# Where the row factor of a pre-norm is applied in a two-layer encoder trunk on eight cores

## The chip, the cores and the metric

The kernel runs on one Trainium2 chip with all 8 cores, each on its own 128 rows of the sequence (with 64 rows of halo before them), with no exchange between cores. The metric is the device time in microseconds of the slowest core. Shorter is better. A change of less than about 2% can't be told from none by the verdicts used here.

## The reference, cut to what matters

Two layers: a gMLP mixer (A), a feed-forward block, windowed attention (B), a feed-forward block. Each of the four sub-layers f is wrapped as h = h + post_norm(f(pre_norm(h))). The widths are D = 1024, the FFN's hidden width 2816, float32 everywhere.

```python
def rms_norm(x, g):
    y = xf * lax.rsqrt(jnp.mean(xf * xf, axis=-1, keepdims=True) + EPS)
    return y * g

def swiglu(hn, w_gate_up, w_down):
    gate, up = jnp.split(hn @ w_gate_up, 2, axis=-1)
    return (jax.nn.silu(gate) * up) @ w_down
...
kv = rms_norm(h, kv_norm) @ w_kv            # k is turned by rope, v is used as it is
q = apply_rope(rms_norm(h, norm_mix_pre[1]) @ w_q, cos, sin)
...
h = h + rms_norm(mix, norm_mix_post[layer])
h = h + rms_norm(swiglu(rms_norm(h, norm_ffn_pre[layer]), ...), norm_ffn_post[layer])
```

The factor rsqrt(mean(h*h) + EPS) is one number per row of h. It may be multiplied in before a projection (to the rows that enter it) or after (to the rows that come out of it).

## The kernel before, in words

Every weight streams from memory once, in 100 units of 1 MB (`weights`, 128x2048 float32). SyncE's queue loads unit i into a buffer `raw`; ScalarE's `hi(i)` rounds it to a reduced float format in `WH[i % 4]`; VectorE's `lo(i)` writes the remainder raw - WH into `WL[i % 4]` and so frees `raw`. `hi(i)` waits until TensorE has finished unit i - 4, whose buffer it overwrites. Activations are split the same way: TensorE transposes 128 columns at a time into PSUM (`norm_transposes`), ScalarE rounds the result (`xt_hi`), VectorE writes the remainder (`xt_lo`), both into `XS` (`XQ` for the queries). One projection is then three matmul passes per tile: high part with WH, low part with WH, high part with WL. TensorE works through "slabs" of 512 output columns, two units each. In the gMLP and the first FFN a slab has passes for the core's own rows (`slab_own`, line 525) and for the halo (`slab_halo`, line 532); in the attention and the second FFN own rows alone.

Each engine's program is written out by hand, in order, and engines wait for one another on counting semaphores. Nothing is reordered: an instruction that waits holds up all behind it.

Between two sub-layers stands a junction, `norm(n)` for n = 1, 2 (after the gMLP, after the first FFN), and the same steps written out for n = 3 (after the attention). It has these steps for a tile t, "h" for halo and "o" for own rows:

- ScalarE squares the sub-layer's result y and sums each row (`square_halo`, `square_own`, line 915, in two halves), GpSimd makes the row factor of the post-norm (`y_stat`), VectorE multiplies y by the gain row (`gain_own`) and adds the scaled result to h (`residual`, line 1168).
- ScalarE squares the new h and sums each row (`square_h`, lines 895 and 902), GpSimd makes the row factor of the pre-norm, `h_rstd` (`h_stat`, lines 476, 481, 484).
- VectorE computes h x h_rstd x gain (`normed`, line 1134). TensorE transposes that (line 623), and `xt_hi`, `xt_lo` follow.

The halo goes first: its steps run while TensorE still does the last four units of the own rows, and its transposes stand inside the last of these. While the own rows go through their steps, TensorE has halo passes to do: at junction 1 those of slab S_G0 and half of S_G0 + 1, at junction 2 those of the key and value projection. At junction 3 there is no halo; TensorE runs 40 transposes of the identity that nobody reads (`keep_warm(0, WARM_NORM)`). Among the steps of a junction stand conversions of the next weights: `hi(u)` to `hi(u + 3)` on ScalarE, `lo(u)` to `lo(u + 3)` on VectorE, where u is the first unit of the next sub-layer (U_G0 at junction 1, U_KV at junction 2, whose next units are the queries' U_Q, U_Q + 1). ScalarE's order at junctions 1 and 2 is, in the code:

```python
                hi(u)
                square_h(n, "h")
                hi(u + 1)
                xt_hi(n, "h", 0)
                square_own(n, 0)
                square_own(n, 1)
                hi(u + 2)
                square_h(n, "o")
```

In the FFN, ScalarE applies silu to the gate half of a slab (`silu`, `halo_silu`), VectorE multiplies it by the up half out of PSUM, and TensorE transposes the product. In the attention VectorE turns keys and queries with the tables `rope_o`, `rope_h`, and copies the values into `vz_own`, `vz_halo`.

Of the kernel before, what the change touches and what calls it, by code (L numbers as in the profile page):

```python
# [105 lines left out]
WARM_NORM = 40  # L106
# [44 lines left out]
def build_trunk(nc, x_own, x_halo, weights, gains, b_twice, b_below, b_sign, ln_gb, ws_own, ws_halo, bs_own, bs_halo,  # L151
# [4 lines left out]
    def sb(name, shape, dtype=F32, at=None):  # L156
# [142 lines left out]
        sem(n) for n in ("kv_shifted", "kv_added", "k_prod", "k_rot", "k_tr", "k_copied", "v_placed")]  # L299
    q_prod, q_rot, q_tr, q_copied = [sem(n) for n in ("q_prod", "q_rot", "q_tr", "q_copied")]  # L300
# [63 lines left out]
    with nc.Block() as block:  # L364
# [155 lines left out]
        def _(pe):  # L520
# [356 lines left out]
        def _(act):  # L877
# [11 lines left out]
            def square_h(n, t):  # L889
                if t == "h":  # L890
                    if n == 0:
                        act.wait_ge(x_loaded[t], 16)
                    else:
                        act.wait_ge(h_new, Y_BEFORE[n, t] + 1)
                    nc.scalar.activation(xn_halo[:, :], h_halo[:, :], ACT.Square, accum_out=h_ssq[t][:, 0:1]).then_inc(h_sq, 1)
                    return
                for e, o in enumerate(own_halves(n) if n else range(2)):
                    if n == 0:
                        act.wait_ge(x_loaded[t], 16)
                    else:  # L900
                        act.wait_ge(h_new, Y_BEFORE[n, t] + e + 1)
                    nc.scalar.activation(xn_own[:, half_of(o)], h_own[:, half_of(o)], ACT.Square, accum_out=h_ssq[t][:, e:e + 1]).then_inc(h_sq, 1)  # L902
# [90 lines left out]
            def norm(n):  # L993
# [18 lines left out]
            def silu(layer, c):  # L1012
# [9 lines left out]
                nc.scalar.activation(u_own[c % 2][:, 0:256], ps[:, j % 2, 0:256], ACT.Silu).then_inc(act_own, 1)  # L1022
# [17 lines left out]
            def halo_silu(c):  # L1040
                act.wait_ge(ffn_added, c + 1)
                nc.scalar.activation(u_halo[c % 2][:, 0:256], u_halo[c % 2][:, 0:256], ACT.Silu).then_inc(act_halo, 1)
# [56 lines left out]
            square_h(3, "o")  # L1099
            for q in range(2):  # L1100
                xt_hi(3, "o", q)
            hi(U_G1 + 3)
# [5 lines left out]
        def _(dve):  # L1108
# [426 lines left out]
```

## Time and profile before

| | |
|---|---|
| two runs | 490.84 us and 529.43 us |
| profiled execution | 490.05 us, of which 488.2 us from the first to the last instruction of its slowest core |
| spans of the eight cores | 481.3 to 488.2 us |
| TensorE busy | 464.3 us, 95% of the span |
| VectorE, ScalarE, GpSimd busy | 347.6 us (71%), 276.9 us (57%), 28.3 us (6%) |
| weights moved | 112.52 MB, 230 GB/s over the span |

The upper of the two runs is one in which the cores of a die were granted a lower clock; 490.84 us is the one to compare with. All times below are of the slowest core, in us from the start of its span. In a row of the timeline stand the start, the duration, the engine, the line of the code, the operation, what it writes and reads, how many instructions of the kind are merged, and in brackets how long the engine had been idle before it and who ended that. PEld is TensorE's weight load, which runs beside the matmuls.

### The profile page before, as it was taken

The page shows a single profiled execution, that of the slowest core. Times are in us where ns is not written, and L with a number is a line of the kernel's source. Part 1 is how long each engine was busy: PE and PEld are TensorE (multiplying, and loading weights), DVE is VectorE, ACT ScalarE, POOL GpSimd, SP SyncE. Part 2 cuts the span into 40 slices and gives each one's busy share as a digit, 9 for nine tenths or more (in the row PEclk, how much of TensorE's full clock was granted, in tenths as well). Part 3 has the DMA queues.
Part 4 walks back from the last instruction along what each step waited for, and adds up shares of the span by engine and source line. Part 5 has one row for each costly group of instructions (what it writes and reads, how often), then busy time and mean ns, then how long its engine had stood idle before and what let it go on. Part 6 is the DMA issues. An engine that isn't in the chain of part 4 may idle for free.

```text
span 488.2 us, 5474 instructions; the slowest of 8 cores (481.3 to 488.2 us)
## 1 busy us (share of the span) xinstructions
PE 464.3 (95%) x2152; PEld 367.1 (75%) x2152; DVE 347.6 (71%) x354; ACT 276.9 (57%) x310; POOL 28.3 (6%) x54
## 2 busy tenths in 40 slices
PE   8999999999998999999999999979899899898994
PEld 6777776676886687888888888767677788676873
DVE  2788687876438767767666554679995796988865
ACT  5676652633346556565465533654884784777662
POOL 4013010000002200000000000210000100000000
PEclk9999999999999999999999999979999999999998
DMA  7999939977444489975666656206977199999981
GB/s 200 337 310 290 312 75 206 300 202 222 171 173 139 133 259 254 326 289 196 231 211 247 207 224 247 98 0 230 296 252 256 35 284 312 334 345 336 345 294 43
DMA packets 18231, 112.52 MB, mean 230 GB/s; under 512 B 2577, under 2 KB 2705, under 8 KB 5658
## 3 DMA queue, kind: packets, MB, share of 16 engines
q1 hardware_dynamic: 18190, 112.14, 71.7%
q8 instruction: 17, 0.28, 0.2%
q14 instruction: 8, 0.07, 0.1%
q10 hardware_dynamic: 16, 0.03, 0.0%
HBM read 111.64 MB, written 0.52 MB: 230 GB/s over the span
## 4 chain that ended last, share of the span: by engine, by line
PE 63%; DVE 14%; DMA 12%; ACT 5%; POOL 2%; issue 2%; POOLq 0%; DVEq 0%; ACTq 0%
PE ps L525 32%; PE ps L532 20%; DMA raw<-weights 12%; DVE WL L1114 7%; ACT WH L887 3%; PE ps L680 3%; PE ps L623 1%; PE ps L652 1%; PE ps L653 1%; PE ps L638 1%; PE ps L651 1%; PE ps L640 1%; DVE XS L1140 1%; PE ps L688 1%; ACT xn_own L902 1%
## 5 line engine op out<-in xcount | busy, mean ns | idle before, releaser
L1114 DVE TENSOR_TENSOR WL<-raw,WH 128x2048 fp32r<-128x2048 f32 x98 | 223.3, 2288 | 75.7 <-ACT WH L887 75.7
L887 ACT ACTIVATE WH<-raw 128x2048 fp32r<-128x2048 f32 x98 | 187.3, 1914 | 94.1 <-PE ps L525 52.5
L525 PE MATMUL ps<-WH,XS 128*128 128x512 f32 (+1 forms) x496 | 123.9, 391 | 0.2
L525 PEld LDWEIGHTS ps<-WH,XS 128*128 128x128 f32 x496 | 92.2, 190 | 19.5 <-issue 0.6
L525 PE MATMUL ps<-WL,XS 128*128 128x512 f32 (+1 forms) x248 | 66.0, 388 | 0.0
L525 PE MATMUL ps<-WH,HS 128*128 128x512 f32 x240 | 59.6, 390 | 0.0
L525 PEld LDWEIGHTS ps<-WL,XS 128*128 128x128 f32 x248 | 46.6, 190 | 9.4
L525 PEld LDWEIGHTS ps<-WH,HS 128*128 128x128 f32 x240 | 44.8, 188 | 9.6 <-issue 0.4
L532 PE MATMUL ps<-WH,XS 128*128 128x512 f32 (+1 forms) x160 | 44.5, 400 | 1.6 <-DVE XS L1140 1.6
L532 PE MATMUL ps<-WL,XS 128*128 128x512 f32 (+1 forms) x160 | 42.1, 385 | 0.1
L532 PEld LDWEIGHTS ps<-WH,XS 128*128 128x128 f32 x160 | 27.9, 188 | 11.1 <-issue 3.6
L938 ACT ACTIVATE shift<-ps 64x512 f32<-64x512 f32 x19 | 11.3, 595 | 42.8 <-PE ps L525 42.8
L532 PEld LDWEIGHTS ps<-WL,XS 128*128 128x128 f32 x160 | 29.5, 188 | 6.4 <-DVE WL L1114 0.5
L525 PE MATMUL ps<-WL,HS 128*128 128x512 f32 x120 | 32.6, 393 | 0.2 <-DVE WL L1114 0.2
L525 PEld LDWEIGHTS ps<-WL,HS 128*128 128x128 f32 x120 | 22.2, 188 | 5.4 <-DVE WL L1114 0.8
L680 PE MATMUL ps<-ident 128*128 128x128 f32 x160 | 23.0, 310 | 1.6 <-POOL ident L457 1.6
L680 PEld LDWEIGHTS ps<-ident 128*128 128x128 f32 x160 | 21.4, 162 | 4.0 <-issue 2.1
L532 PE MATMUL ps<-WH,HS 128*128 128x512 f32 x76 | 21.0, 398 | 0.0
L532 PE MATMUL ps<-WL,HS 128*128 128x512 f32 x76 | 20.4, 390 | 0.0
L926 ACT ACTIVATE XS<-ps 128x512 fp32r<-128x512 f32 x11 | 6.5, 597 | 18.7 <-PE ps L623 18.6
L638 PE MATMUL ps<-ident,u_own 128*128 128x128 f32 x60 | 13.5, 275 | 3.8 <-DVE u_own L1312 3.2
L532 PEld LDWEIGHTS ps<-WL,HS 128*128 128x128 f32 x76 | 14.3, 188 | 3.1
(172 smaller groups left out, 412.7 us busy)
## 6 DMA issues: line engine op xcount, KB each, us to landing
raw<-weights SPq DMA_DIRECT2D x98, 1024.0 KB, 9.4
ln<-ln_gb SPq DMA_DIRECT2D x8, 256.0 KB, 15.7
g_post<-gains SPq DMA_DIRECT2D x4, 512.0 KB, 13.1
g_pre<-gains SPq DMA_DIRECT2D x3, 512.0 KB, 10.5
raw<-weights SPq DMA_DIRECT2D x2, 512.0 KB, 9.1
h_own<-x_own SPq DMA_DIRECT2D x1, 512.0 KB, 4.3
g_q<-gains SPq DMA_DIRECT2D x1, 512.0 KB, 14.0
y<-xn_own SPq DMA_DIRECT2D x2, 256.0 KB, 2.3
```

The lines of the kernel that those rows point to most:

```text
L525: mm = nc.tensor.matmul(dst, own_part(x, k, part), w[u % NW][:, slot * width:(slot + 1) * width], start=k == first, stop=k == last)
L532: mm = nc.tensor.matmul(dst, x[:, k, P:2 * P], w[u % NW][:, slot * width:(slot + 1) * width], start=k == first, stop=k == last)
L623: mm = nc.tensor.transpose(view[:, i, :], src[0:r, k * P:(k + 1) * P], ident[0:r, 0:r])
L638: mm = nc.tensor.transpose(dst[:, 0:P], u_own[r][:, i * P:(i + 1) * P], ident[:, :])
L640: mm = nc.tensor.transpose(dst[:, P:2 * P], u_pad[r][:, i * P:(i + 1) * P], ident[:, :])
L651: nc.tensor.matmul(ps[:, MIX, c], ws_oo[:, g, :], v_own[:, w], start=True, stop=False)
L652: nc.tensor.matmul(ps[:, MIX, c], ws_h[:, g, 0:P], v_halo[:, w], start=False, stop=True)
L680: nc.tensor.transpose(ps[:, bank, 0:P], ident[:, :], ident[:, :])
L887: nc.scalar.activation(WH[i % NW][:, :], raw[r][:, :], ACT.Copy).then_inc(w_hi, 1)
L926: nc.scalar.activation(xs_part(n, t, ks, 0), view, ACT.Copy).then_inc(x_hi, 1)
L938: nc.scalar.activation(shift[e % 2][:, :], ps[HALO:P, 2 + j % 2, :], ACT.Copy).then_inc(shifted, 1)
L1114: nc.vector.tensor_tensor(WL[i % NW][:, :], raw[RAW[i][0]][:, :], f(WH[i % NW][:, :]), ALU.subtract).then_inc(w_lo, 1)
```

## The change

The row factor h_rstd of the pre-norms at junctions 1 to 3 no longer goes into the rows that are transposed. `normed` becomes `gained`, h x gain alone, and waits for the new h in place of h_rstd. The factor is applied later: as the scale of silu on the gate half, as a scalar factor in the multiplication by the up half, to the rope tables (so to keys and queries) and in the copies of the values. The first junction of the kernel (n = 0) is left as it was.

With it the order changes. `residual` and `gained` run half by half for the own rows (`new_own`). `square_h` writes its squares over `xn`, which TensorE now transposes at that time, so it waits for the transposes and stands after them; in `norm(n)` on ScalarE `xt_hi` of the halo moves ahead of it, and `hi(u + 1)`, `hi(u + 2)` both stand behind it and ahead of `square_own`. VectorE's `lo(u + 1)` stands behind the halo's `xt_lo` at both junctions. TensorE no longer does the first half of slab S_G0 + 1's halo passes ahead of the own transposes of junction 1. WARM_NORM goes from 40 to 24.

```diff
-WARM_NORM = 40
+WARM_NORM = 24
...
             slab_halo(S_G0, U_G0)
-            slab_halo(S_G0 + 1, U_G0 + 2, [0])
             norm_transposes(1, "o")
             slab_own(S_G0, U_G0, norm=(1, "o"))
-            slab_halo(S_G0 + 1, U_G0 + 2, [1])
-            slab_own(S_G0 + 1, U_G0 + 2)
+            slab(S_G0 + 1, U_G0 + 2)
...
                 hi(u)
+                xt_hi(n, "h", 0)
                 square_h(n, "h")
                 hi(u + 1)
-                xt_hi(n, "h", 0)
+                hi(u + 2)
                 square_own(n, 0)
                 square_own(n, 1)
-                hi(u + 2)
-                square_h(n, "o")
+                hi(u + 3)
                 for q in range(2):
                     xt_hi(n, "o", q)
-                hi(u + 3)
+                    square_h(n, "o", [q])
...
-                nc.scalar.activation(u_own[c % 2][:, 0:256], ps[:, j % 2, 0:256], ACT.Silu).then_inc(act_own, 1)
+                act.wait_ge(h_root, TILE[2 * layer + 1, "o"] + 1)
+                nc.scalar.activation(u_own[c % 2][:, 0:256], ps[:, j % 2, 0:256], ACT.Silu, scale=h_rstd["o"][:, 0:1]).then_inc(act_own, 1)
...
-            def normed(n, t):
-
-                dve.wait_ge(h_root, TILE[n, t] + 1)
+            def gained(n, t, c=slice(0, D)):
+
                 dve.wait_ge(g_pre_loaded, G_PRE[n])
...
+                dve.wait_ge(h_new, Y_BEFORE[n, t] + 1 + (t == "o" and c.start > 0))
+                nc.vector.tensor_tensor(xn[t][:, c], h_tile[t][:, c], g_pre[0:rows[t], c], ALU.mult).then_inc(x_ready, 1)
...
                 residual(n, "h")
+                gained(n, "h")
                 lo(u)
-                normed(n, "h")
-                if n == 1:
-                    lo(u + 1)
                 xt_lo(n, "h", 0)
+                lo(u + 1)
                 gain_own(n, 0)
                 gain_own(n, 1)
-                residual(n, "o")
-                if n == 1:
-                    lo(u + 2)
-                normed(n, "o")
+                new_own(n)
                 xt_lo(n, "o", 0)
+
+            def new_own(n):
+                for o in range(2):
+                    residual(n, "o", [o])
+                    gained(n, "o", half_of(o))
...
-                    op = nc.vector.tensor_tensor(u_own[r][:, 0:256], u_own[r][:, 0:256], ps[:, b, 256:BANK], ALU.mult)
+                    op = nc.vector.scalar_tensor_tensor(out=u_own[r][:, 0:256], in0=ps[:, b, 256:BANK], scalar=h_rstd["o"][:, 0:1],
+                                                        in1=u_own[r][:, 0:256], op0=ALU.mult, op1=ALU.mult)
...
-            lo(U_Q)
             for q in range(2):
                 xt_lo(2, "q", q)
             lo(U_Q + 1)
+            dve.wait_ge(attn_loaded, 16 * 4)
+            dve.wait_ge(h_root, TILE[2, "o"] + 1)
+            nc.vector.tensor_scalar(rope_o[:, :, :], rope_o[:, :, :], h_rstd["o"][:, 0:1], None, ALU.mult).then_inc(rope_scaled, 1)
+            nc.vector.tensor_scalar(rope_h[:, :, :], rope_h[:, :, :], h_rstd["h"][:, 0:1], None, ALU.mult).then_inc(rope_scaled, 1)
+            dve.wait_ge(rope_scaled, 2)
...
-            residual(3, "o")
-            normed(3, "o")
+            new_own(3)
```

What stands on ScalarE at junction 1 before, where `WH_53` to `WH_56` are the four buffers of `hi(u)` to `hi(u + 3)`, `t_halo<-ps` begins the halo's steps, and the row with `y_ssq_o` is `square_own`:

```order
L921 ACTIVATE t_halo<-ps 64x1024
L906 ACTIVATE xn_halo,y_ssq_h<-t_halo 64x1024
L887 ACTIVATE WH_53<-raw_50 128x2048
L895 ACTIVATE xn_halo,h_ssq_h<-h_halo 64x1024
L887 ACTIVATE WH_54<-raw_51 128x2048
L926 ACTIVATE XS<-ps 128x8x64
L915 ACTIVATE xn_own,y_ssq_o<-ps 128x512 x2
L887 ACTIVATE WH_55<-raw_52 128x2048
L902 ACTIVATE xn_own,h_ssq_o<-h_own 128x512 x2
L926 ACTIVATE XS<-ps 128x4x128 x2
L887 ACTIVATE WH_56<-raw_49 128x2048
```

And now (line numbers are those of the changed kernel):

```order
L922 ACTIVATE t_halo<-ps 64x1024
L907 ACTIVATE xn_halo,y_ssq_h<-t_halo 64x1024
L886 ACTIVATE WH_53<-raw_50 128x2048
L927 ACTIVATE XS<-ps 128x8x64
L895 ACTIVATE xn_halo,h_ssq_h<-h_halo 64x1024
L886 ACTIVATE WH_54<-raw_51 128x2048
L886 ACTIVATE WH_55<-raw_52 128x2048
L916 ACTIVATE xn_own,y_ssq_o<-ps 128x512 x2
L886 ACTIVATE WH_56<-raw_49 128x2048
L927 ACTIVATE XS<-ps 128x4x128
L903 ACTIVATE xn_own,h_ssq_o<-h_own 128x512
L927 ACTIVATE XS<-ps 128x4x128
```

Both conversions WH_54 and WH_55 have moved in between the halo's rounding `XS<-ps` and the squares of the own result; before, one stood ahead of the rounding and the other behind the squares. At junction 2 the same rows stand in the same order.

VectorE at junction 1 before, from the halo's residual on (`WL_57` to `WL_60` are the buffers of `lo(u)` to `lo(u + 3)`):

```order
L1168 SCALAR_TENSOR_TENSOR h_halo<-t_halo,y_rstd_h,h_halo 64x1024
L1114 TENSOR_TENSOR WL_57<-raw_50,WH_53 128x2048
L1134 SCALAR_TENSOR_TENSOR xn_halo<-h_halo,h_rstd_h,g_pre 64x1024
L1114 TENSOR_TENSOR WL_58<-raw_51,WH_54 128x2048
L1140 TENSOR_TENSOR XS<-ps,XS 128x8x64
L1160 TENSOR_TENSOR t_own<-ps,g_post 128x512 x2
L1168 SCALAR_TENSOR_TENSOR h_own<-t_own,y_rstd_o,h_own 128x512 x2
L1114 TENSOR_TENSOR WL_59<-raw_52,WH_55 128x2048
L1134 SCALAR_TENSOR_TENSOR xn_own<-h_own,h_rstd_o,g_pre 128x512 x2
L1140 TENSOR_TENSOR XS<-ps,XS 128x4x128 x2
```

And now:

```order
L1169 SCALAR_TENSOR_TENSOR h_halo<-t_halo,y_rstd_h,h_halo 64x1024
L1136 TENSOR_TENSOR xn_halo<-h_halo,g_pre 64x1024
L1117 TENSOR_TENSOR WL_57<-raw_50,WH_53 128x2048
L1141 TENSOR_TENSOR XS<-ps,XS 128x8x64
L1117 TENSOR_TENSOR WL_58<-raw_51,WH_54 128x2048
L1161 TENSOR_TENSOR t_own<-ps,g_post 128x512 x2
L1169 SCALAR_TENSOR_TENSOR h_own<-t_own,y_rstd_o,h_own 128x512
L1136 TENSOR_TENSOR xn_own<-h_own,g_pre 128x512
L1169 SCALAR_TENSOR_TENSOR h_own<-t_own,y_rstd_o,h_own 128x512
L1136 TENSOR_TENSOR xn_own<-h_own,g_pre 128x512
L1141 TENSOR_TENSOR XS<-ps,XS 128x4x128 x2
L1117 TENSOR_TENSOR WL_59<-raw_52,WH_55 128x2048
```

The gained halo stands right behind its residual; WL_58 has moved from ahead of the halo's `XS` to behind it, directly ahead of the own result's gain; WL_59 has moved from between residual and norm to behind the own `XS`.

## Rows read from the trace of the kernel before

**Rows 1.** What TensorE waited for in all: us, times, longest

```profile
PE ps L623 <- DVE xn_own L1134: 5.5, 3, 3.4
...
PE ps L623 <- DVE xn_halo L1134: 1.7, 2, 0.8
```

**Rows 2.** Timeline, TensorE at junction 1

```profile
150.16 1.97 PE L525 MATMUL ps<-WH,HS 128*128 128x512 f32 x8
...
152.96 0.71 PE L623 MATMUL ps<-ident,xn_halo 64*128 64x64 f32 x8 [0.83 <-DVE xn_halo L1134]
...
155.76 1.20 PE L532 MATMUL ps<-WH,XS 128*128 128x512 f32 x4 [0.97 <-DVE XS L1140]
...
162.58 1.32 PE L623 MATMUL ps<-ident,xn_own 128*128 128x128 f32 x8 [0.71 <-DVE xn_own L1134]
...
164.02 2.08 PE L525 MATMUL ps<-WH,XS 128*128 128x512 f32 x8
...
176.81 1.07 PE L532 MATMUL ps<-WH,XS 128*128 128x512 f32 x4
```

**Rows 3.** Timeline, ScalarE and GpSimd at junction 1

```profile
145.56 1.90 ACT L887 ACTIVATE WH<-raw 128x2048 fp32r<-128x2048 f32 x1
...
148.75 1.06 ACT L895 ACTIVATE xn_halo<-h_halo 64x1024 f32<-64x1024 f32 x1 [1.28 <-DVE h_halo L1168]
...
149.80 1.90 ACT L887 ACTIVATE WH<-raw 128x2048 fp32r<-128x2048 f32 x1
...
153.70 0.60 ACT L926 ACTIVATE XS<-ps 128x512 fp32r<-128x512 f32 x1 [2.00 <-PE ps L623]
...
154.19 0.59 ACT L915 ACTIVATE xn_own<-ps 128x512 f32<-128x512 f32 x1
...
155.97 0.55 POOL L484 TENSOR_TENSOR y_rstd_o<-y_ms_o,half 128x1 f32<-128x1 f32 x1
...
158.60 2.07 POOL L476 TENSOR_SCALAR h_ms_o<-h_ssq_o 128x1 f32<-128x1 f32 x1 [2.09 <-ACT xn_own L902]
```

**Rows 4.** Timeline, VectorE at junction 1

```profile
145.76 1.24 DVE L1152 TENSOR_TENSOR t_halo<-t_halo,g_post 64x1024 f32<-64x1024 f32 x1 [1.29 <-ACT xn_halo L906]
...
147.44 1.28 DVE L1168 SCALAR_TENSOR_TENSOR h_halo<-t_halo,y_rstd_h,h_halo 64x1024 f32<-64x1024 f32 x1 [0.44 <-POOL y_rstd_h L484]
...
158.34 2.28 DVE L1114 TENSOR_TENSOR WL<-raw,WH 128x2048 fp32r<-128x2048 f32 x1
```

**Rows 5.** Timeline, TensorE at junction 2

```profile
311.62 1.98 PE L525 MATMUL ps<-WH,HS 128*128 128x512 f32 x8
...
316.54 1.21 PE L532 MATMUL ps<-WH,XS 128*128 128x256 f32 x8 [0.28 <-DVE XS L1140]
...
322.13 1.97 PE L623 MATMUL ps<-ident,xn_own 128*128 128x128 f32 x8 [3.42 <-DVE xn_own L1134]
```

**Rows 6.** Timeline, VectorE where the first queries are turned

```profile
335.21 0.69 DVE L1348 TENSOR_TENSOR qa<-ps,rope_o 128x512 f32<-128x512 f32 x1 [0.33 <-PE ps L525]
```

**Rows 7.** Timeline, junction 3

```profile
376.84 4.53 PE L680 MATMUL ps<-ident 128*128 128x128 f32 x40
...
377.83 0.69 DVE L1160 TENSOR_TENSOR t_own<-ps,g_post 128x512 f32<-128x512 f32 x1 [2.03 <-ACT xn_own L915]
...
378.76 1.42 DVE L1168 SCALAR_TENSOR_TENSOR h_own<-t_own,y_rstd_o,h_own 128x512 f32<-128x512 f32 x2 [0.24 <-POOL y_rstd_o L484]
...
382.77 1.32 PE L623 MATMUL ps<-ident,xn_own 128*128 128x128 f32 x8 [1.40 <-DVE xn_own L1134]
```

**Rows 8.** Timeline, VectorE: a product with a row scalar, and one without

```profile
81.87 0.49 DVE L1223 SCALAR_TENSOR_TENSOR u_own<-ps,bs_o,u_own 128x256 f32<-128x256 f32 x1 [1.58 <-PE ps L653]
...
172.09 0.42 DVE L1312 TENSOR_TENSOR u_own<-u_own,ps 128x256 f32<-128x256 f32 x1
```

**Rows 9.** Stretch after junction 2's transposes: busy by engine, clock, DMA, GB/s

```profile
322.00:328.00 6.00, 5.87 (x28) 5.64 (x28) 4.83 (x7) 3.25 (x4) 0.00 (x0) 0.51 0.00 0
```

**Rows 10.** Timeline of core 2, TensorE right after junction 3's transposes

```profile
379.83 3.65 PE L525 MATMUL ps<-WH,XS 128*128 128x512 f32 x8
```

More of the change, by code:

```diff
@@ L887, in hi, with square_h @@
                 nc.scalar.activation(WH[i % NW][:, :], raw[r][:, :], ACT.Copy).then_inc(w_hi, 1)
-            def square_h(n, t):
+            def square_h(n, t, es=range(2)):
                 if t == "h":
@@ L893, in square_h @@
                     else:
-                        act.wait_ge(h_new, Y_BEFORE[n, t] + 1)
+                        act.wait_ge(x_tr, XT_BEFORE[n, t] + 1)
                     nc.scalar.activation(xn_halo[:, :], h_halo[:, :], ACT.Square, accum_out=h_ssq[t][:, 0:1]).then_inc(h_sq, 1)
                     return
-                for e, o in enumerate(own_halves(n) if n else range(2)):
+                for e in es:
                     if n == 0:
@@ L900, in square_h @@
                     else:
-                        act.wait_ge(h_new, Y_BEFORE[n, t] + e + 1)
-                    nc.scalar.activation(xn_own[:, half_of(o)], h_own[:, half_of(o)], ACT.Square, accum_out=h_ssq[t][:, e:e + 1]).then_inc(h_sq, 1)
+                        act.wait_ge(x_tr, XT_BEFORE[n, t] + e + 1)
+                    nc.scalar.activation(xn_own[:, half_of(e)], h_own[:, half_of(e)], ACT.Square, accum_out=h_ssq[t][:, e:e + 1]).then_inc(h_sq, 1)
             def square_halo(n):
@@ L1041, in halo_silu @@
                 act.wait_ge(ffn_added, c + 1)
-                nc.scalar.activation(u_halo[c % 2][:, 0:256], u_halo[c % 2][:, 0:256], ACT.Silu).then_inc(act_halo, 1)
+                act.wait_ge(h_root, TILE[1, "h"] + 1)
+                nc.scalar.activation(u_halo[c % 2][:, 0:256], u_halo[c % 2][:, 0:256], ACT.Silu, scale=h_rstd["h"][:, 0:1]).then_inc(act_halo, 1)
             ffn(0)
@@ L1098, in _ @@
             hi(U_G1 + 2)
-            square_h(3, "o")
             for q in range(2):
                 xt_hi(3, "o", q)
+                square_h(3, "o", [q])
             hi(U_G1 + 3)
@@ L1160, in gain_own, with residual @@
                 nc.vector.tensor_tensor(t_own[:, half_of(o)], ps[:, ACC[n][0] + o, :], g_post[:, half_of(o)], ALU.mult).then_inc(y_gain, 1)
-            def residual(n, t):
+            def residual(n, t, halves_done=range(2)):
                 dve.wait_ge(y_root, TILE[n, t] - 1)
                 dve.wait_ge(y_gain, Y_BEFORE[n, t] + (1 if t == "h" else 2))
-                for c in ([slice(0, D)] if t == "h" else [half_of(o) for o in own_halves(n)]):
+                for c in ([slice(0, D)] if t == "h" else [half_of(o) for o in (own_halves(n) if n == 4 else halves_done)]):
                     dst = xn_own if n == 4 else h_tile[t]
@@ L1318, in ffn @@
                         dve.wait_ge(act_halo, acts + c + 1)
-                        nc.vector.tensor_tensor(u_halo[r][:, 0:256], u_halo[r][:, 0:256], u_halo[r][:, 256:BANK], ALU.mult).then_inc(hidden, 1)
+                        nc.vector.scalar_tensor_tensor(out=u_halo[r][:, 0:256], in0=u_halo[r][:, 256:BANK], scalar=h_rstd["h"][:, 0:1],
+                                                       in1=u_halo[r][:, 0:256], op0=ALU.mult, op1=ALU.mult).then_inc(hidden, 1)
                 down = (U_D0, U_D1)[layer]
```

14 lines of the change are left out of this document (7 added, 7 removed).

## The prediction, made before the changed kernel had run

> **What bounds the kernel now.** I began with the page's busy times: TensorE is busy for 464.3 us of a span of 488.2, so only about 24 us of the span can be won without taking matmuls away. The list of who waited for whom says which waits the change is about: TensorE waited for `xn_own` at three places, 5.5 us in all, and for `xn_halo` at two, 1.7 us [rows 1]. Those are the operands that carried the row factor. The timelines of the three junctions show how they are spread. At junction 1 the halo's transposes waited 0.83 us, the halo's slab 0.97 us and the own transposes 0.71 us [rows 2]; at junction 2 the own transposes waited 3.42 us [rows 5]; at junction 3 they waited 1.40 us, after 4.53 us of transposes that only fill time [rows 7]. Everything outside the junctions is bound by TensorE, VectorE or the weights' DMA, and there the change swaps instructions of nearly one size.
>
> **What the change removes.** Ahead of the transposes the chain was: new h, squares on ScalarE, three small GpSimd steps, product on VectorE. From the new h's residual to the transposes that took 382.77 - 378.76 = 4.01 us at junction 3 [rows 7]. Now the first half's transposes follow after one half residual and one half product: 1.42 / 2 = 0.71 and about 0.69 (a 128x512 product [rows 7]), 1.40 us together; the second half's follow 1.40 later, so at 2.80 us. I take a product of two SBUF operands at the price of one from PSUM; the 64x1024 product out of SBUF took 1.24 us [rows 4], which says the same.
>
> **What it moves, junction 1.** TensorE's rhythm is 56 matmuls from 164.02 to 176.81, 0.228 us each [rows 2].
> - The halo. Its residual ends at 147.44 + 1.28 = 148.72, its product now at 149.96 [rows 4]. TensorE stands in the last unit's high passes until 150.16 + 8 x 0.228 = 151.99, so the transposes start there instead of at 152.96. Gained so far: 1.0 us.
> - ScalarE. It is free at 145.56 + 1.90 = 147.46 [rows 3], but next in its queue is now `xt_hi` of the halo, which waits for those transposes; it idles for 5.3 us in which `hi(u + 1)` ran before. `xt_hi` starts 0.74 after the transposes (153.70 - 152.96), at 152.73. `square_h` follows 0.49 later (154.19 - 153.70), at 153.22; `hi(u + 1)` 1.05 after that (149.80 - 148.75), at 154.27 to 156.17; `hi(u + 2)` directly behind it to 158.0; so the squares of the own result start at about 157.95 in place of 154.19 [rows 3]. That is 3.76 us later, and the whole own chain is queued behind it. VectorE is not later: its `lo(u + 1)` (2.28 us [rows 4]) waits for `hi(u + 1)` and ends at 158.5.
> - The own chain. Squares to GpSimd's row factor of the post-norm took 156.52 - 154.19 = 2.33 us [rows 3], so the residual starts at 160.28, the first transposes at 161.7 and the second at 163.1. They started at 162.58 and, half of 1.32 later, at 163.24 [rows 2]. Of the shortened chain nothing but 0.2 us is left for the slab, whose first matmul comes when both are through: 163.8 for 164.02.
> - The cover. Before, TensorE had done 24 halo matmuls by then; now it does 16, since 8 are moved behind the own slab. They still have to be done: 8 x 0.228 = 1.82 us. Junction 1 costs 1.82 - 0.2 = +1.6 us, and TensorE is idle for some 4.5 us between 154 and 164.
>
> **Junction 2** has the same ScalarE order, so I carry over the distances from the last unit's high passes: 161.7 - 150.16 = 11.54 and 163.1 - 150.16 = 12.94. From 311.62 [rows 5] this puts the transposes at 323.2 and 324.6. They stood at 322.13 and, half of 1.97 later, at 323.1. So the wait of 3.42 us does not shrink: the slab starts about 1.4 us later, and the halo's key and value passes, which start 1 us earlier, only widen the gap behind them. Behind it VectorE scales two small tables and copies the values with a scalar; 128x256 with a row scalar took 0.49 us, without one 0.42 [rows 8], so all of this is about 0.4 us more in front of the turning of the queries, where VectorE had 0.33 us of slack [rows 6]. I put 0.1 on the path. Junction 2: +1.5 us.
>
> **Junction 3** has no conversion moved ahead of the squares. The residual starts at 378.76 as before, transposes at 380.16 and 381.56 instead of 382.77 and 383.43 [rows 7]. The 24 fill transposes end at 376.84 + 24/40 x 4.53 = 379.6, so they are not in the way. Junction 3: -1.9 us. DMA idles there because all `raw` buffers are full, and is started again by VectorE's conversions behind these transposes, so it starts 1.9 us earlier too and the gain should last to the end.
>
> **The FFNs' edits** I cost at nothing. 22 multiplications get the row scalar, 11 more on the halo: 33 x 0.07 = 2.3 us [rows 8], beside a VectorE that is busy for 71% of the span and waits there for ScalarE's conversions. If that cover were gone it would be +2.3. The Trainium skill (ScalarE: Activation LUTs, What ACT_TABLE_LOAD costs) puts some 93 ns on an activation for a scale that it reads from a pointer; no row of before shows a silu with one, and the sum does without it.
>
> **The clock.** After junction 2's wait of 3.42 us TensorE was granted 0.51 of its clock for 6 us, the lower of its two levels, 1.2 GHz [rows 9]. After junction 3's wait of 1.40 us core 2 fell to it: 8 matmuls took 3.65 us, where they took 2.08 at 2.4 GHz [rows 2, 10], 1.6 us lost. Junction 1's waits did not bring it down on the slowest core. With idle waits of 2.3 us and 1.4 us close together there now, I expect it to fall. Bounds: 0, and 3 us if the 6 us of [rows 9] all lie over matmuls. Part of it lies over idle time, so I take 1.0 us, nearer to core 2's 1.6. Junctions 2 and 3 keep what they had.
>
> **The sum**, against the profiled execution's 490.05 us, which agrees with the undisturbed one of the two runs, 490.84: 490.05 + 1.6 + 1.5 - 1.9 + 1.0 = 492.25, say 492.2 us. What a measurement of this kernel can tell from no change is about 2%, 9.8 us.
>
> **The rivals.**
> - *The shorter chain wins at all three junctions.* If the conversions ahead of the squares turn out to be hidden, junction 1 loses its three waits and that for `lo(u + 1)`, some 2.5 us, junction 2 about 2.6 of its 3.42, junction 3 its 1.9: 490.05 - 7.0 = 483 us. For it: these waits are what [rows 1] lists. Against it: ScalarE's queue is in order, and 147.46, 152.73 and 1.90 are plain rows [rows 3]. With only half of it, 486.5.
> - *The clock falls at junction 1 and covers matmuls throughout, and does so again at junction 3.* This is the one that ends slower: 490.05 + 1.2 + 3.0 + 1.6 = 495.9, up to 498 if junction 2's longer idle time lengthens its stretch by 2 us. For it: [rows 9, 10]. Against it: junction 3's idle time shrinks from 1.40 to about 0.6 us. It would decide for "slower" only with some 20 us at half the clock instead of before's share, which three junctions hardly hold.
> - *GpSimd is held up, and silu with it.* GpSimd's `h_ms_o` took 2.07 us for one number per row while VectorE's conversion ran, from 158.34 to 160.62; the heavier step `y_rstd_o`, a power, took 0.55 us with no conversion beside it [rows 3, 4]. At junction 3 the factor is now asked for at 383.7, while VectorE has four conversions in a row, 4 x 2.2 us, to about 392.5. If GpSimd gets in between none of them, the factor is there at 393.4, silu and product end at 394.3, and TensorE, which wants that PSUM bank again two slabs after 382.25, at 393.2, waits 1.1 us: 493.3. If GpSimd gets in after each, silu is late by 1 us and nobody waits. The Trainium skill (SBUF — State Buffer, Who interferes with whom) says that a VectorE operation with two SBUF inputs and a GpSimd operation exclude each other, and that whoever issues first blocks the other; this row agrees. The rule speaks against the change, since it puts a use of the factor behind conversions, and by it this rival's time is what it would come to.
>
> **How the numbers follow.** Forecast (489.5 to 494.5): 0.62. Shorter chain wins, wholly or half (482 to 488.5): 0.12. Clock (494.5 to 499.9): 0.17. GpSimd alone: 0.05, inside the forecast's range. Something slower than 499.9: 0.04. For 8 in 10 the range runs from 487 to 497. Faster by over 2% means below 480.3, a quarter of the shorter chain's chance at most: 0.03. Slower 0.04, within 2% 0.93.
>
> **What would show it.** In the changed profile: ScalarE idle for about 5 us ahead of the halo's `XS` at junctions 1 and 2; `square_own` about 7.8 us after the start of the last high passes (before 4.0); TensorE's waits for `xn_own` about 2 us at junction 1 and over 5 at junction 2; 64 matmuls, not 56, between the own slab and slab S_G0 + 2; at junction 3 the transposes 1.4 us behind the residual. The forecast is wrong if `hi(u + 1)` does not stand in the own chain's way, or if the granted clock stays full at junction 1 or is low for far longer.

## The result, and the profile after

The changed kernel takes 495.48 us in the median of its runs, the kernel before 491.4 us. The ratio is 1.0091, 95% interval 1.0072 to 1.0109, or some 4.5 us more: clear of no change, and under the 2% that the verdicts used here can call slower. Executions in which the cores of a die were granted a lower clock than the others are left out of the ratios and of the means over executions, and in the table below such a pair of cores, at a clock of 0.95, makes the last two columns of g1_gpsimd and g2_cover some 2 us too long.

The page of the changed kernel:

```profile
span 493.3 us, 5475 instructions; the slowest of 8 cores (484.0 to 493.3 us)
PE 465.3 (94%) x2136; PEld 366.5 (74%) x2136; DVE 350.3 (71%) x356; ACT 278.3 (56%) x310; POOL 35.5 (7%) x54
PEclk9899999999999799999999999979889999999999
```

and the clock row of the kernel before (core 6, where the page above is of core 0):

```profile
PEclk9999999999999999999999999979999999999998
```

TensorE does 16 transposes fewer and is still busy 1.0 us longer (465.3 for 464.3). That goes with a lower clock, and the clock rows show where it is new: slice 14 of 40 (160.3 to 172.7 us, junction 1) and slices 29 and 30 (345.3 to 370.0, the attention). Slice 27 (from 320.6, junction 2) was at 7 before too. Slice 2 (12.3 to 24.7 us) lies ahead of everything that the change touches; two of the eight cores dip there in either kernel. What TensorE waited for, where [rows 1] had 5.5 us for `xn_own` and 1.7 for `xn_halo`:

```profile
PE ps L624 <- DVE xn_own L1136: 9.7, 6, 5.5
```

The waits for the halo are gone, those for the own rows have grown by 4.2 us. Timeline of the changed kernel, core 0, junction 1 (for [rows 2], [rows 3], [rows 4]):

```profile
149.96 1.98 PE L526 MATMUL ps<-WH,HS 128*128 128x512 f32 x8
151.87 0.71 PE L624 MATMUL ps<-ident,xn_halo 64*128 64x64 f32 x8
...
152.61 0.60 ACT L927 ACTIVATE XS<-ps 128x512 fp32r<-128x512 f32 x1 [5.34 <-PE ps L624]
...
154.15 3.70 ACT L886 ACTIVATE WH<-raw 128x2048 fp32r<-128x2048 f32 x2
154.33 0.18 POOL L477 TENSOR_SCALAR h_ms_h<-h_ssq_h 64x1 f32<-64x1 f32 x1 [7.12 <-ACT xn_halo L895]
...
156.08 2.29 DVE L1117 TENSOR_TENSOR WL<-raw,WH 128x2048 fp32r<-128x2048 f32 x1 [2.14 <-ACT WH L886]
...
157.75 0.58 ACT L916 ACTIVATE xn_own<-ps 128x512 f32<-128x512 f32 x1
...
158.42 1.19 PE L533 MATMUL ps<-WL,XS 128*128 128x512 f32 x4 [1.13 <-DVE WL L1117]
...
161.62 1.11 PE L624 MATMUL ps<-ident,xn_own 128*128 128x128 f32 x4 [2.02 <-DVE xn_own L1136]
...
163.08 1.12 PE L624 MATMUL ps<-ident,xn_own 128*128 128x128 f32 x4 [0.34 <-DVE xn_own L1136]
163.85 3.66 PE L526 MATMUL ps<-WH,XS 128*128 128x512 f32 x8
```

The order acts as forecast, step by step: halo transposes at 151.87 (151.99), its rounding at 152.61 after 5.34 us of idle ScalarE (152.73, 5.3), own squares at 157.75 (157.95), own transposes at 161.62 and 163.08 (161.7, 163.1). Right behind them the eight high passes of the own slab take 3.66 us, where [rows 2] had 2.08. The stretch of time, first in the changed kernel (core 0), then in the kernel before (core 6); the last three columns are the granted clock, the DMA share and GB/s:

```profile
164.00:168.00 4.00, 4.00 (x12) 3.19 (x12) 3.23 (x4) 1.21 (x3) 2.65 (x2) 0.59 0.02 4
```

```profile
164.00:168.00 4.00, 3.98 (x18) 3.31 (x19) 2.88 (x3) 3.24 (x3) 0.00 (x0) 1.00 0.36 147
```

TensorE is busy for all four microseconds in both, but does 12 matmuls in one and 18 in the other: the granted clock of 0.59 means that it is at 1.2 GHz for most of the stretch. Junction 2 of the changed kernel, core 0 (for [rows 5]):

```profile
314.92 1.98 PE L526 MATMUL ps<-WH,HS 128*128 128x512 f32 x8
...
326.58 1.12 PE L624 MATMUL ps<-ident,xn_own 128*128 128x128 f32 x4 [5.46 <-DVE xn_own L1136]
```

Junction 3 of the changed kernel, core 0 (for [rows 7]):

```profile
383.29 2.78 PE L681 MATMUL ps<-ident 128*128 128x128 f32 x24
...
385.21 0.75 DVE L1169 SCALAR_TENSOR_TENSOR h_own<-t_own,y_rstd_o,h_own 128x512 f32<-128x512 f32 x1 [0.24 <-POOL y_rstd_o L485]
...
386.81 0.66 PE L624 MATMUL ps<-ident,xn_own 128*128 128x128 f32 x4 [0.74 <-DVE xn_own L1136]
...
388.68 2.10 PE L526 MATMUL ps<-WH,XS 128*128 128x512 f32 x8
```

From residual to first transposes 1.60 us (forecast 1.40; before 4.01), and the clock stays up (2.10 us for eight).

**The table by stage.** The slowest core is another one in each execution, so the cores' means tell more. Each stage runs between two rows of TensorE's timeline: J1 from the last eight `WH,HS` passes ahead of the halo's transposes to the first `u_own` transposes behind it; FFN from there to the same eight passes of junction 2; J2 to the first `WH,XQ`; Q to the first `qrot` transposes; att(ention) to the last `WH,OS` passes; J3 to the first `WH,XS` behind them; the rest is the second FFN. Means over the eight cores of the profiled execution, in us; "low" is the number of cores whose attention took over 38 us (the others took 36.7 to 37.8):

```
run               J1     FFN    J2     Q     att   low  J3     rest    mean span
before            31.21  130.26 17.55  8.02  36.99  1   10.08  103.39  485.8
after             34.32  130.33 18.56  7.99  37.90  4    8.11  103.27  488.9
e1_order          33.20  130.32 18.03  7.87  36.73  0    8.11  101.41  484.6
e2_one_conv       34.26  130.31 18.52  8.00  38.75  7    8.11  101.90  488.3
e4_filler         32.70  130.32 17.72  7.87  37.27  2    8.11  102.37  484.5
e5_again          31.24  130.25 17.44  8.03  37.11  1    7.98  102.13  482.6
g1_gpsimd         30.51  130.32 16.72  7.92  36.99  1    8.11  105.29  483.7
g2_cover          28.83  130.32 16.69  7.93  37.28  2    8.12  105.17  482.4
g3_warm_all       32.69  130.33 17.72  7.87  36.88  0    8.12  101.43  483.9
g4_before_filler  31.28  130.25 16.43  8.48  37.56  3   10.08  101.53  484.3
h1_best           28.83  130.32 15.13  7.87  36.78  0    8.12  102.02  477.2
```

Before to after: J1 +3.1, J2 +1.0, attention +0.9, J3 -2.0, together all of the mean span's 3.1. The slowest core went up by more, 488.2 to 493.3.

### The profile page after: what moved, and what is told of

It reads as the page before. It is cut to its first block, busy times and chain, and to the rows that moved or that the text cites. A ratio compares the mean times of both kernels' runs of the same rounds, so it can differ in the third digit from the quotient of the medians.

```text
span 493.3 us, 5475 instructions; the slowest of 8 cores (484.0 to 493.3 us)
## 1 busy us (share of the span) xinstructions
PE 465.3 (94%) x2136; PEld 366.5 (74%) x2136; DVE 350.3 (71%) x356; ACT 278.3 (56%) x310; POOL 35.5 (7%) x54
## 4 chain that ended last, share of the span: by engine, by line
PE 65%; DMA 13%; DVE 11%; ACT 6%; issue 3%; POOL 2%; DVEq 0%; POOLq 0%; SPq 0%; ACTq 0%
PE ps L526 34%; PE ps L533 21%; DMA raw<-weights 12%; DVE WL L1117 4%; ACT WH L886 4%; DMA h_own<-x_own 1%; PE ps L824 1%; PE ps L653 1%; POOL h_ms_o L482 1%; PE ps L624 1%; PE ps L654 1%; DVE h_own L1169 1%; PE ps L639 1%; PE ps L652 1%; PE ps L641 1%
## 5 line engine op out<-in xcount | busy, mean ns | idle before, releaser
L526 PE MATMUL ps<-WH,XS 128*128 128x512 f32 (+1 forms) x496 | 125.9, 396 | 1.7 <-DVE XS L1141 1.7
L526 PEld LDWEIGHTS ps<-WH,XS 128*128 128x128 f32 x496 | 93.3, 193 | 21.0 <-DVE XS L1141 2.1
L526 PEld LDWEIGHTS ps<-WH,HS 128*128 128x128 f32 x240 | 44.8, 188 | 9.6 <-issue 0.4
L533 PE MATMUL ps<-WH,XS 128*128 128x512 f32 (+1 forms) x160 | 45.1, 404 | 0.8 <-DVE XS L1141 0.8
L533 PEld LDWEIGHTS ps<-WH,XS 128*128 128x128 f32 x160 | 28.1, 190 | 10.8 <-issue 2.9
L681 PE MATMUL ps<-ident 128*128 128x128 f32 x144 | 19.3, 295 | 1.6 <-POOL ident L458 1.6
L681 PEld LDWEIGHTS ps<-ident 128*128 128x128 f32 x144 | 17.7, 152 | 3.2 <-POOL ident L458 1.5
L533 PEld LDWEIGHTS ps<-WH,HS 128*128 128x128 f32 x76 | 13.8, 188 | 3.6 <-issue 0.8
```

Source lines behind the costliest of these rows:

```text
L526: mm = nc.tensor.matmul(dst, own_part(x, k, part), w[u % NW][:, slot * width:(slot + 1) * width], start=k == first, stop=k == last)
L533: mm = nc.tensor.matmul(dst, x[:, k, P:2 * P], w[u % NW][:, slot * width:(slot + 1) * width], start=k == first, stop=k == last)
L681: nc.tensor.transpose(ps[:, bank, 0:P], ident[:, :], ident[:, :])
```

## The experiments

**e1_order: is it the two conversions?**

```diff
+                hi(u + 1)
                 xt_hi(n, "h", 0)
                 square_h(n, "h")
-                hi(u + 1)
-                hi(u + 2)
                 square_own(n, 0)
                 square_own(n, 1)
+                hi(u + 2)
                 hi(u + 3)
```

> The changed kernel with ScalarE's queue at junctions 1 and 2 put back in one respect: hi(u + 1) ahead of the halo's rounding, hi(u + 2) behind the squares of the own result. Nothing else differs. Theory A (the order of the queues costs the time): ScalarE no longer idles for 5.3 us ahead of the halo's rounding, the squares of the own result start about 3.6 us earlier, at 4.2 us after the start of the last high passes instead of 7.8. VectorE's lo(u + 1) then ends 2.2 us earlier and is what the own gain waits for, so the own transposes start about 2.5 us earlier at both junctions: some 5 us less than the changed kernel, a ratio to the kernel before of 0.995 to 0.999. Theory B (the time is lost to the lower clock alone, the order is hidden): the stretches of the junctions shrink by less than 1 us each, ratio 1.007 to 1.009. Theory C (the operations with a row scalar cost it, over the FFNs): no difference, ratio 1.009.

490.69 us, ratio 1.0021 (0.9998 to 1.0044): most of the loss is gone, though less is won than expected. In the trace junction 1 is still 2.0 us above the kernel before (33.20 for 31.21), since the clock fell there on all eight cores in this run too. Timeline of core 3:

```profile
150.18 1.98 PE L526 MATMUL ps<-WH,HS 128*128 128x512 f32 x8
...
154.07 2.28 DVE L1117 TENSOR_TENSOR WL<-raw,WH 128x2048 fp32r<-128x2048 f32 x1
...
154.37 0.58 ACT L916 ACTIVATE xn_own<-ps 128x512 f32<-128x512 f32 x1
154.55 1.85 POOL L477 TENSOR_SCALAR h_ms_h<-h_ssq_h 64x1 f32<-64x1 f32 x1 [7.12 <-ACT xn_halo L895]
...
157.11 0.19 POOL L477 TENSOR_SCALAR y_ms_o<-y_ssq_o 128x1 f32<-128x1 f32 x1
...
158.41 0.75 DVE L1169 SCALAR_TENSOR_TENSOR h_own<-t_own,y_rstd_o,h_own 128x512 f32<-128x512 f32 x1 [0.85 <-POOL y_rstd_o L485]
...
160.01 0.66 PE L624 MATMUL ps<-ident,xn_own 128*128 128x128 f32 x4 [1.89 <-DVE xn_own L1136]
```

Counted from the start of the last high passes, the own squares start 3.6 us earlier than in the changed kernel (4.19 for 7.79), but the own transposes only 1.83 earlier (9.83 for 11.66). Part of the difference is on GpSimd: its step for the halo's factor took 1.85 us beside VectorE's conversion and ended with it, and the own rows' step stood behind. In the changed kernel the same step took 0.18 with no conversion beside it. The Trainium skill (SBUF — State Buffer, Who interferes with whom) has the two exclude each other when VectorE reads two SBUF operands; both numbers agree.

**e2_one_conv: is one of them enough?** Only `hi(u + 2)` goes behind the squares.

```diff
                 hi(u + 1)
-                hi(u + 2)
                 square_own(n, 0)
                 square_own(n, 1)
+                hi(u + 2)
                 hi(u + 3)
```

> The changed kernel with only hi(u + 2) moved behind the squares of the own result at junctions 1 and 2; hi(u + 1) stays where the change put it. Theory A1 (each conversion on ScalarE ahead of the squares costs its 1.85 us): junctions 1 and 2 are 1.85 us shorter each, 3.7 us together, ratio to before 1.001 to 1.003. Theory A2 (it is the pair hi(u + 1) and VectorE's lo(u + 1) behind it that holds the own chain; lo(u + 1) ends at 158.4 in the changed kernel's trace, and the own gain starts at 158.5): the squares start 1.85 us earlier but the own transposes hardly move, 0.0 to 0.2 us, ratio 1.008 to 1.009.

494.4 us, ratio 1.0092 (1.0057 to 1.0127): nothing is won, and junction 1 takes 34.26 us for 34.32. Core 6:

```profile
156.18 0.58 ACT L916 ACTIVATE xn_own<-ps 128x512 f32<-128x512 f32 x1
156.31 2.29 DVE L1117 TENSOR_TENSOR WL<-raw,WH 128x2048 fp32r<-128x2048 f32 x1 [2.14 <-ACT WH L886]
...
156.93 1.72 POOL L477 TENSOR_SCALAR y_ms_o<-y_ssq_o 128x1 f32<-128x1 f32 x1 [1.57 <-ACT xn_own L916]
...
158.51 1.28 DVE L1161 TENSOR_TENSOR t_own<-ps,g_post 128x512 f32<-128x512 f32 x2
```

The squares start earlier, but VectorE's `lo(u + 1)`, which waits for `hi(u + 1)`, now holds back the gain of the own rows until 158.51, as in the changed kernel (158.52). The delay is that of a pair, `hi(u + 1)` on one engine and `lo(u + 1)` on the other.

**e4_filler: what is order, and what is clock?** The order stays as changed; TensorE's idle time at junctions 1 and 2 is filled with transposes of the identity.

```diff
-            slab_halo(S_G0, U_G0)
+            slab_halo(S_G0, U_G0, [0])
+            keep_warm(TR, 3)
+            slab_halo(S_G0, U_G0, [1])
+            keep_warm(TR, 16)
             norm_transposes(1, "o")
...
+            keep_warm(TR, 46)
             norm_transposes(2, "o")
```

> The changed kernel with transposes of the identity that nobody reads put into TensorE's waits: 3 between the halo passes of slab S_G0 and 16 ahead of the own transposes at junction 1, 46 ahead of those at junction 2. They write banks that are free and should end before the operands come. No order on another engine changes. Theory B (the lower clock takes what the prediction undersized): the granted clock stays at its upper level at both junctions, junction 1 is shorter by 1 to 2 us, junction 2 by 1 to 2 us, and the slowest core by 2 to 4 us: ratio to before 1.001 to 1.005. Theory A alone (the order is all): nothing changes, ratio 1.009. If filling a wait makes the kernel slower, the transposes came too late to end in time.

490.42 us, ratio 1.0026 (0.9989 to 1.0063), for the changed kernel's 1.0091: filling the idle time of two junctions takes back some 3 us. Core 1 at junction 1, its timeline and then its stretch:

```profile
159.37 1.91 PE L681 MATMUL ps<-ident 128*128 128x128 f32 x16
161.54 0.66 PE L624 MATMUL ps<-ident,xn_own 128*128 128x128 f32 x4 [0.25 <-DVE xn_own L1140]
...
163.41 2.08 PE L526 MATMUL ps<-WH,XS 128*128 128x512 f32 x8
```

```profile
160.00:168.00 8.00, 6.95 (x40) 5.71 (x39) 7.02 (x8) 4.62 (x8) 3.19 (x2) 1.00 0.28 117
```

The clock is 1.00, the eight passes are back at 2.08 us, and all eight cores take 32.68 to 32.72 us for J1. So the order alone costs 32.70 - 31.21 = 1.5 us, and the fall of the clock 34.32 - 32.70 = 1.6 us in the mean, up to 2.2 on a core. It fell on all eight.

**e5_j3_only and e5_again: does junction 3's gain last?** The kernel before, with the changed order, products and silu at junction 3 and behind it alone.

```diff
-WARM_NORM = 40
+WARM_NORM = 24
...
-            square_h(3, "o")
             for q in range(2):
                 xt_hi(3, "o", q)
+                square_h(3, "o", [q])
...
-            residual(3, "o")
-            normed(3, "o")
+            for o in range(2):
+                c = half_of(o)
+                nc.vector.scalar_tensor_tensor(out=h_own[:, c], in0=t_own[:, c], scalar=y_rstd["o"][:, 0:1], in1=h_own[:, c],
+                                               op0=ALU.mult, op1=ALU.add).then_inc(h_new, 1)
...
+                nc.vector.tensor_tensor(xn_own[:, c], h_own[:, c], g_pre[:, c], ALU.mult).then_inc(x_ready, 1)
```

> The kernel before with the change at junction 3 alone: gain without the row factor half by half, silu and the up product of the second FFN with the factor, 24 filling transposes in place of 40. Junctions 1 and 2 and the first FFN as before. Theory of the prediction: the new h to the first transposes shrinks from 4.0 to 1.4 us and the slab starts 1.9 us earlier; 1.9 us less in all, ratio to before 0.996. Rival (the second FFN is set by the weights' transfers or by GpSimd's late row factor, which gives the gain back): ratio 0.999 to 1.001, with the stretch from the slab to the end longer by 1 to 2 us.

> The kernel of e5_j3_only once more, for a ratio beside the stages of its trace: the kernel before, with the change at junction 3 alone. If junction 3's 2 us are really won and not given back, the ratio is 1 - 2.0/490 = 0.996, with all other stages as before. If the end of the kernel takes them back, it is 1.000.

The first has two runs that count, 485.38 and 488.08 us (the others 541.03 and 541.46), too few for a ratio; in its trace J3 took 7.97 us and the span's mean was 481.9. The second: 488.48 us, ratio 0.9966 (0.9948 to 0.9984), 1.7 us of 490. Of the gain of 2.1 us in J3 (10.08 to 7.98) the time shows 1.7 us, by the interval 0.8 to 2.5, so it is not taken back.

**g1_gpsimd: the own rows first on GpSimd.** e1_order's kernel with

```diff
                 y_stat(n, "h")
-                h_stat(n, "h")
                 y_stat(n, "o")
+                h_stat(n, "h")
                 h_stat(n, "o")
```

> The kernel of e1_order with one more edit: at junctions 1 and 2 GpSimd makes the own post-norm's row factor ahead of the halo's pre-norm factor, which nobody needs before the FFN. In e1_order the halo's first step took 1.85 us (154.55 to 156.40), the time that VectorE's lo(u + 1) ran, and the own factor, queued behind it, was there at 158.37. Theory D (two engines exclude each other, and the order on GpSimd carries it into the own chain): the own first step still waits for lo(u + 1) to end at 156.4, but the factor is there at 157.6, and the own transposes start 0.8 us earlier, about 9.0 us after the start of the last high passes instead of 9.8: stretches of junctions 1 and 2 together 1.6 us shorter than in e1_order, ratio to before 0.995 to 0.999. Rival (VectorE's gain is what the residual waits for, ending at 157.55): same to 0.1 us.

488.39 us, ratio 0.9957 (0.9927 to 0.9987). Core 5:

```profile
147.90 1.97 PE L526 MATMUL ps<-WH,HS 128*128 128x512 f32 x8
...
151.79 2.28 DVE L1117 TENSOR_TENSOR WL<-raw,WH 128x2048 fp32r<-128x2048 f32 x1
...
152.84 1.28 POOL L477 TENSOR_SCALAR y_ms_o<-y_ssq_o 128x1 f32<-128x1 f32 x1 [7.70 <-ACT xn_own L916]
...
156.97 0.66 PE L624 MATMUL ps<-ident,xn_own 128*128 128x128 f32 x4 [1.13 <-DVE xn_own L1136]
```

The own transposes start 9.07 us behind the last high passes, 0.76 less than e1_order's 9.83. So GpSimd's order was 0.76 of the 1.77 us that e1_order's earlier squares did not bring; for the rest, the own rows' step and the own gain both still wait for VectorE's conversion to end, at 154.07. J1 takes 30.11 us on six cores, 31.7 on the two whose clock fell; in e1_order it had fallen on all.

**g2_cover: put the cover back.** g1_gpsimd's kernel, with the high halo passes of slab S_G0 + 1 again ahead of the own transposes.

```diff
             slab_halo(S_G0, U_G0)
+            for e in range(2):
+                pe.wait_ge(w_hi, U_G0 + 2 + e + 1)
+                halo_pass(WH, U_G0 + 2 + e, with_xs(slab_tiles(2 + (S_G0 + 1) % 2, e)), BANK, first=0)
             norm_transposes(1, "o")
             slab_own(S_G0, U_G0, norm=(1, "o"))
-            slab(S_G0 + 1, U_G0 + 2)
+            slab(S_G0 + 1, U_G0 + 2, halo_high=False)
```

> The kernel of g1_gpsimd with TensorE's cover given back as far as the order allows: both high passes of the halo of slab S_G0 + 1 (8 matmuls, 1.8 us) stand ahead of the own transposes of junction 1, where TensorE waits, and no longer in the slab. Theory A (8 matmuls moved out of the cover cost their 1.82 us): junction 1 is 1.3 to 1.8 us shorter than in g1_gpsimd, some of it also because less idle time brings the lower clock less often. Rival (the passes wait for hi(u + 3) and hold the own transposes): no shorter, or longer by up to 0.5 us.

The runs scattered too far for a ratio (491.71 to 539.83); the trace has J1 at 28.83 us on all eight cores, 1.3 below g1_gpsimd's six good ones and 2.4 below before.

**g3_warm_all: the attention's clock.** e4_filler's kernel, with fill transposes in the attention too.

```diff
-            keep_warm(TR, WARM_QUERIES)
+            keep_warm(TR, WARM_QUERIES + 7)
             queries(1)
+            keep_warm(TR, 5)
             probs_back(0)
+            keep_warm(TR, 2)
             probs_back(1)
             pe.wait_ge(q_copied, 2)
             scores(2)
+            keep_warm(TR, 2)
             values(0)
```

> The kernel of e4_filler with more transposes that nobody reads in the attention: 7 more ahead of the second queries' transposes, 5 ahead of the first probabilities', 2 ahead of the second, 2 ahead of the values. Theory E (the stretch of the attention, 36.7 us on some cores and 39.0 on others, is longer where the granted clock falls there, and TensorE's waits bring that): 36.7 to 37.0 us on all eight cores, where e4_filler had two at 38.9 and the changed kernel four; the slowest core 0.5 to 1.5 us less than e4_filler. Rival (the clock falls there for another reason than the waits): as many cores at 39.

495.38 us with a wide scatter, ratio 1.0044 (0.9987 to 1.01): as a time inconclusive. In the trace no core's attention is near 39 us; seven are at 36.7 to 36.9 and one at 37.79, with a mean clock of 0.999, so its extra 1 us is waiting.

**g4_before_filler: what did the kernel before lose to the clock?** The kernel before, with 28 fill transposes ahead of the own transposes of junction 2.

```diff
+            keep_warm(TR, 28)
             norm_transposes(2, "o")
```

> The kernel before with 28 transposes of the identity put into TensorE's wait of 3.42 us at junction 2, nothing else. Theory B (the lower clock behind that wait costs by itself): granted clock at its upper level through junction 2, its stretch 15.7 to 16.2 us on all cores, where the kernel before had 16.9 on three and 17.9 to 18.2 on five; 1.5 us less on average, ratio 0.996 to 0.998. Rival (the other engines set this stretch, so TensorE's clock there is hidden): 16.9 us and more, ratio 1.000.

497.58 us, ratio 0.9999 (0.9932 to 1.0066), again scattered: as a time it shows no gain, and can't exclude the expected one. In the trace J2 takes 16.43 us on every core for 17.55, and the queries' stretch behind it 8.48 for 8.02, so 0.7 of 1.1 us is kept. It gives the size of junction 2's order effect, both kernels with fill transposes there: 17.72 (e4_filler) - 16.43 = 1.3 us at the start of the queries, but only 25.59 - 24.91 = 0.7 us at their end (J2 and Q together), where the kernel before gives back a part of its lead.

**h1_best: all of it together.** g2_cover's kernel with g3_warm_all's fill in the attention (7, 5, 2, 2) and

```diff
+            keep_warm(TR, 22)
             norm_transposes(2, "o")
```

> The changed kernel with all that the runs point to: ScalarE converts one weight tile ahead of the halo's copies and two behind the squares, GpSimd does the own rows' mean and root first, both halo high passes of the next slab stand ahead of the own transposes of junction 1, and fill transposes of the identity (22 ahead of the own transposes of junction 2, 7, 5, 2 and 2 in the attention) keep TensorE's granted clock. If order and clock are the whole of what the change lost: junction 1 stays at g2_cover's 28.8 us against 31.2 before, junction 2 takes 15.7 to 16.0 on all cores against 17.55 before, the attention 36.7 on all cores against 36.7 to 38.8 before, junction 3 8.1 against 10.08; 2.4 + 1.7 + 0.3 + 2.0 = 6.4 us less in the mean over cores, so a profiled execution of 481 to 484 us and a ratio of 0.984 to 0.990. If instead the stretches give the time back further on (GpSimd's chain or the weights' conversions become the bound), the queries' stretch or the FFN grows by as much and the ratio stays at g1_gpsimd's 0.9957 or above.

483.48 us, ratio 0.9862 (0.984 to 0.9884): 6.8 us faster than before, some 11 faster than the changed kernel, inside what was expected. Core 1, the slowest, at junction 1:

```profile
158.72 1.19 PE L533 MATMUL ps<-WH,XS 128*128 128x512 f32 x4 [0.23 <-ACT WH L894]
159.76 1.07 PE L625 MATMUL ps<-ident,xn_own 128*128 128x128 f32 x8
161.13 2.06 PE L526 MATMUL ps<-WH,XS 128*128 128x512 f32 x8 [0.30 <-ACT XS L935]
```

and what its TensorE still waited for:

```profile
PE ps L625 <- DVE xn_own L1144: 2.8, 4, 0.8
```

The short chain is now hidden at junction 1 behind matmuls that had to be done anyway, and no wait for the own rows is longer than 0.8 us (9.7 in all and 5.5 the longest in the changed kernel). The granted clock is 0.995 to 0.999 on all cores.

## Why the prediction was right or wrong, by its steps

The result, 495.48 us, lies above the forecast's 489.5 to 494.5 and inside its wide range of 487 to 497. About 1 us of the distance to 492.2 is the base: the measured ratio makes 494.5 of the forecast's 490.05. The change itself cost some 4.5 us where +2.2 was forecast.

- **Junction 1, order: +1.6 forecast, +1.5 measured** (e4_filler, clock held). The cause of the late start is shown as well: with `hi(u + 1)` and `hi(u + 2)` put back the own transposes come 1.83 us earlier (e1_order), with `hi(u + 2)` alone put back time and stage stay as they were (e2_one_conv).
- **Junction 2, order: +1.5 forecast, +1.3 measured** at the start of the queries, 0.7 at their end. The own transposes came 11.66 us behind the last high passes (326.58 - 314.92; forecast 11.54).
- **Junction 3: -1.9 forecast, -2.0 measured,** and kept to the end (e5_again).
- **The FFNs' edits: nothing forecast, 0.07 us measured** (130.26 to 130.33). VectorE's product took 0.473 us for 0.409 and silu 0.467 for 0.377, all of it beside other work. The Trainium skill (ScalarE: Activation LUTs, What ACT_TABLE_LOAD costs) has some 93 ns for a scale read from a pointer; the trace's 90 ns agree.
- **The clock: this is the step that failed.** The term was "I take 1.0 us, nearer to core 2's 1.6", at junction 1 alone, with "junctions 2 and 3 keep what they had". In the means over cores of the profiled executions junction 1 alone lost 1.6 us (34.32 - 32.70), because hardly any of the fall lay over idle time: own transposes and slab followed at once. Junction 2 lost 0.8 us to the start of the queries, 0.3 less than before's 17.55 - 16.43 = 1.1; to their end it lost 26.55 - 25.59 = 1.0, 0.3 more than before's 25.57 - 24.91 = 0.7. And the attention, which the forecast didn't have at all, lost 0.9: four cores took 38.9 to 39.0 us there, before it was one. That is 2.2 us, or 2.8 with junction 2 taken to the end of the queries, in place of 1.0. The times bear the size out: fill transposes at junctions 1 and 2 alone take the ratio from 1.0091 to 1.0026. That the attention's share comes from the change, and not from chance, is not shown (last section).
- **The sum and the slowest core.** With the order's parts, 1.5 + 1.3 - 2.0 = 0.8 (forecast 1.2), the stages give 3.0 of the 3.1 us by which the mean span rose in the profiled executions. The slowest core lay 2.4 us above that mean before and 4.4 after, but this is mostly chance: cores 1, 2 and 5 of the changed kernel had the fall at the same three places as core 0 and ended 1.9 to 3.5 us before it, and of core 0's 4.4 us some 1.6 lay ahead of junction 1 and 1.4 in the rest. Over executions the slowest core lies 3.3 us above its mean in eleven of the changed kernel, 2.6 in twelve of the kernel before, while the mean span itself goes from 485.4 to 490.1 and the mean clock from 0.990 to 0.978. So nearly all of the loss is one of all cores. The profiled execution, at a mean clock of 0.981, caught 3.1 us of it; in which stage the rest lies no trace shows.
- **The rivals.** The one on the clock came closest, with 495.9 us: it had junction 1's fall over matmuls, as measured, but at 3.0 us for 1.6 (2.2 at most), and a second fall at junction 3, where there was none. That its time fits is partly luck. The shorter chain did not win at junctions 1 and 2, because it started 3.8 us later (its squares 7.79 us behind the last high passes, 4.03 before); with the chain started on time it does (g1_gpsimd, h1_best). GpSimd was held up, by more than the rival had it (the factor is there at 397.29 for 393.4), and this cost next to nothing. Changed kernel, core 0, behind junction 3:

```profile
390.20 8.89 DVE L1117 TENSOR_TENSOR WL<-raw,WH 128x2048 fp32r<-128x2048 f32 x4
...
390.27 4.46 POOL L482 TENSOR_SCALAR h_ms_o<-h_ssq_o,h_ms_o 128x1 f32<-128x1 f32 x1 [1.28 <-ACT xn_own L903]
394.82 2.47 POOL L485 TENSOR_TENSOR h_rstd_o<-h_ms_o,half 128x1 f32<-128x1 f32 x1
...
397.37 1.28 ACT L1024 ACT_TABLE_LOAD   x1 [3.58 <-POOL h_rstd_o L485]
```

ScalarE waited 3.58 us for the factor, TensorE only some 0.1 us: its four matmuls from 398.77 on take 0.91 us at their usual distance, and the first transposes of `u_own` start at 399.80. The product is needed only behind the second slab.

## What to carry to other kernels

A shortened chain gains only if it also starts on time: follow the queue of each engine ahead of its first step, and move conversions that nobody is waiting for behind it, on both engines that share the work of one. Where TensorE idles between short bursts of work, price the granted clock as a loss on the matmuls that follow, at every such place and over all cores, and don't read one execution's slowest core as the rule; fill transposes in the idle time are a cheap test of it, and real work is the better fill. A small GpSimd step on the path should not stand behind one that nobody waits for yet.

## What the runs showed of the hardware that was not expected

**The clock falls without one long idle time, and not on every core.** On core 0 of the changed kernel the longest wait at junction 1 was 2.02 us, and the fall began in it (granted clock 0.60 from 160 to 162 us); in the attention the waits were under 1 us (0.50 from 356 to 358 us). The changed kernel's attention, one program on all cores, first on core 0, then on core 3:

```profile
358.34 3.69 PE L824 MATMUL ps<-pT,vz_own 128*128 128x512 f32 x4
```

```profile
355.54 1.98 PE L824 MATMUL ps<-pT,vz_own 128*128 128x512 f32 x4 [0.19 <-ACT pT_halo L1074]
```

Without fill in the attention 23 of 80 cores had it (nine executions of the table, and e5_j3_only's with 2), with fill none of 16. What picks the cores stays open: e1_order and e2_one_conv have the same attention and show 0 and 7. That more falls belong to the changed attention is therefore not shown; 4 cores against 1 may be chance.

**GpSimd is passed over by conversions that stand back to back.** In the rows of junction 3 above, VectorE has four conversions in a row, 2.2 us each. GpSimd's step on 128 numbers, issued 0.07 us behind the first of them, took 4.46 us, the length of two, where the same operation takes 0.26 alone. By the Trainium skill (SBUF — State Buffer, Who interferes with whom) whoever issues first gets the shared ports for the whole instruction and the other fully blocks, so GpSimd could have got in after one conversion; the measured 4.46 us say that it did not. Where no second conversion stood directly behind the first, it did: in e2_one_conv its step ends at 158.65, the conversion at 158.60. What lets the second conversion go ahead is open.
